# Loading W_o, p and the caches after the second group's x is squared, and one step for v's sums of eight tiles

### What is the reference?

```python
def gmlp_mixer(h, w_uv, v_g, w_s, b_s, w_out):
    z = jax.nn.gelu(h @ w_uv)
    u, v = z[..., :GMLP_HALF], z[..., GMLP_HALF:]     # GMLP_HALF = 3072
    v = rms_norm(v, v_g)
    ...
    s = jnp.einsum('gij,bnjgc->bnigc', ws, vb) + b_s[:, :L].T[None, None, :, :, None]
    y = (u * s.reshape(B, T, GMLP_HALF)) @ w_out
    return y, v

def trunk(...):
    h = x
    for i in range(DEPTH):                            # DEPTH = 2
        n = rms_norm(h, g_mix[i])
        y = attention_mixer(n, ...) if i % 2 == 0 else gmlp_mixer(n, ...)
        h = h + y
        n = rms_norm(h, g_ffn[i])
        h = h + jnp.square(jax.nn.relu(n @ ffn_w1[i])) @ ffn_w2[i]
        gate = jax.nn.sigmoid(rms_norm(h, g_ple[i]) @ ple_w_gate[i])
        h = h + gate * (p[i] @ ple_w_proj[i])
```

### Which lines change?

It has two parts. In GpSimd's program, the loads of both W_o blocks and of the first W_1 block of stage 1 move from the last steps of stage 0 to the place right behind the last square of group 1's x; p and the caches (with the two clearings, "memset", of the sample buffers, which stood at the fourth v tile) move behind the transposes of stage 1's tile 0. In the list of steps, the two "rv" steps of the groups 0 and 1, which stood behind the last "vv", become one step for all eight tiles that stands behind the second "uu". The "rv" of group 2 stays where it is.

```diff
+def rv_tiles(s):
+    return [TPS] if s[2] == 2 else list(range(TPS))
...
-    out += [("rv", st, gi) for gi in range(2)]
     queue = []
     for g in range(8):
         for j in range(3):
             for gi in range(ng):
                 out.append(("uu", st, g, j, gi))
+                if (g, j, gi) == (0, 0, 1):
+                    out.append(("rv", st, 0))
                 queue.append(("sp", st, g, j, gi))
...
 # ScalarE and VectorE, step "rv"
-                tl = tiles_of(*span(st, s[2]))
+                tl = rv_tiles(s)
...
 # GpSimd, load_block
                 if gone == ("g01", 0):
                     load_p(0, 1)
-                elif gone == ("g11", 0):
-                    load_p(1, 0)
-                    pool.dma_start(out=kcz, in_=ckz.rearrange("p b g k -> p b (g k)")).then_inc(kcl, 16)
-                    pool.wait_ge(kvi, 5)
-                    for b4 in range(4):
-                        pool.dma_start(out=vca[:, b4, :, 0:64], in_=cvv[:, b4, :, :]).then_inc(kcl, 16)
                 elif gone == ("g01", 1):
                     load_p(1, 1)
...
         for i in range(NWB, len(WBLOCKS)):
             job = WLAST[WBLOCKS[i - NWB]]
-            after.setdefault(job[:-1] if job[0] == "pg" else job, []).append(i)
+            job = job[:-1] if job[0] == "pg" else job
+            if WBLOCKS[i] in (("wo0", 1), ("wo1", 1), ("a00", 1)):
+                job = ("psq", 1, "n0", 1, 7)
+            after.setdefault(job, []).append(i)
...
-            elif s == ("vp", NST - 1, 0, 3):
+            elif s == ("tr", NST - 1, 0):
+                load_p(1, 0)
+                pool.wait_ge(hs, H["w2", 0, 1, 7, 1])
+                pool.dma_start(out=kcz, in_=ckz.rearrange("p b g k -> p b (g k)")).then_inc(kcl, 16)
+                pool.wait_ge(kvi, 5)
+                for b4 in range(4):
+                    pool.dma_start(out=vca[:, b4, :, 0:64], in_=cvv[:, b4, :, :]).then_inc(kcl, 16)
                 pool.wait_ge(aps, AP["ap", NST - 1, "n0", 0, 7])
                 for i in range(2):
                     pool.memset(pz[i], 0.0).then_inc(pzs, 1)
```

More of the change, by code:

```diff
@@ L543, in tabulate @@
         elif k == "rv":
-            for t in tiles_of(*groups_of(st)[s[2]]):
+            for t in rv_tiles(s):
                 RVD.mark((st, t))
@@ L1347, in dve_program @@
             elif k == "rv":
-                tl = tiles_of(*span(st, s[2]))
-                gi = s[2]
+                tl = rv_tiles(s)
                 for t in tl:
-                    dve.wait_ge(ssqs, SSQ["vv", st, gi, 7, t])
+                    dve.wait_ge(ssqs, SSQ["vv", st, gi_of(st, t), 7, t])
                     dve.reduce_sum(rsv_t[:, t:t + 1], ssq_t[:, t * 8:(t + 1) * 8], axis=AX.X).then_inc(rvd, 1)
```

### Where does the old version spend its time?

The page is one execution under the profiler, slowest core; times in us unless marked ns, Lnnn a source line. Parts: engine busy times, 40 slices in busy tenths (PEclk is TensorE's granted clock), DMA queues, the critical chain, the costliest instruction groups (busy, mean ns, idle before and its releaser), DMA issues.

```text
span 2099.0 us, 34464 instructions; the slowest of 8 cores (2084.0 to 2099.0 us)
## 1 busy us (share of the span) xinstructions
PE 1973.2 (94%) x11764; PEld 1010.2 (48%) x11764; DVE 859.1 (41%) x1744; ACT 750.0 (36%) x1505; POOL 258.5 (12%) x329
## 2 busy tenths in 40 slices
PE   6799999989999999998688999998899999999998
PEld 2454444436554444443255555554565555555554
DVE  3344432364563143226344343226646641343136
ACT  5475320253332333014466533115534322432014
POOL 2112002100001200122201200120000002100110
PEclk9899999999999999999799999999899999999999
DMA  8623443334343644348503334231544325433312
GB/s 178 125 42 61 81 80 60 57 55 82 70 74 68 100 74 73 66 69 201 118 4 69 61 61 79 53 56 31 100 79 91 61 47 95 76 67 61 66 26 91
DMA packets 39233, 157.86 MB, mean 75 GB/s; under 512 B 6280, under 2 KB 10888, under 8 KB 28552
## 3 DMA queue, kind: packets, MB, share of 16 engines
q0 software_dynamic: 22784, 129.05, 35.4%
q1 hardware_dynamic: 16280, 26.60, 4.3%
HBM read 273.66 MB, written 11.80 MB: 136 GB/s over the span
## 4 chain that ended last, share of the span: by engine, by line
PE 82%; DVE 5%; DMA 4%; issue 4%; ACT 4%; POOL 1%; SPq 0%; DVEq 0%; ACTq 0%; POOLq 0%
PE pb L994 22%; PE pb L1004 22%; PE pb L1058 9%; PE pb L1028 8%; PE pb L1036 8%; PE pb L878 3%; DMA yT<-hT 3%; PE pb L1020 2%; PE pb L984 2%; DVE nT L1246 2%; PE pb L906 1%; PE pb L1047 1%; PE pb L914 1%; DMA hT<-xT 1%; PE pb L893 1%
## 5 line engine op out<-in xcount | busy, mean ns | idle before, releaser
L994 PE MATMUL pb<-nT,wr 128*128 128x512 bf16 (+1 forms) x2560 | 472.1, 347 | 0.0
L1004 PE MATMUL pb<-arena,wr 128*128 128x512 bf16 (+1 forms) x2560 | 471.9, 347 | 0.0
L1004 PEld LDWEIGHTS pb<-arena,wr 128*128 128x128 bf16 x2560 | 229.1, 98 | 241.6
L994 PEld LDWEIGHTS pb<-nT,wr 128*128 128x128 bf16 x2560 | 229.1, 98 | 241.3
L1317 DVE TENSOR_TENSOR arena<-ad 128x512 bf16<-128x512 f32 x320 | 191.8, 616 | 283.6 <-ACT ad L1190 283.5
L1190 ACT ACTIVATE ad<-pb 128x512 f32<-128x512 f32 x320 | 163.8, 532 | 299.3 <-PE pb L994 297.7
L1074 ACT ACTIVATE sq<-hT 128x512 bf16<-128x512 f32 (+1 forms) x188 | 105.5, 561 | 372.1 <-DVE hT L1328 349.8
L1036 PE MATMUL pb<-nT,wr 128*128 128x512 bf16 (+1 forms) x960 | 194.8, 350 | 6.2 <-ACT arena L1218 6.2
L1028 PE MATMUL pb<-wr,nT 128*128 128x384 bf16 x1088 | 183.6, 331 | 4.9 <-DVE nT L1246 4.8
L1326 DVE TENSOR_TENSOR tp<-pb,rstd 128x512 f32<-128x512 f32 (+1 forms) x80 | 48.9, 611 | 340.1 <-PE pb L1004 339.9
L1058 PE MATMUL pb<-arena,wr 128*128 128x512 bf16 (+1 forms) x960 | 180.3, 351 | 2.1 <-DVE tp L1374 2.1
(11 more groups left out here) (128 smaller groups left out, 1760.8 us busy)
## 6 DMA issues: line engine op xcount, KB each, us to landing
wr<-w POOLq DMA_DIRECT2D x64, 1024.0 KB, 8.8
wr<-w_v POOLq DMA_DIRECT2D x16, 768.0 KB, 7.1
wr<-w_u POOLq DMA_DIRECT2D x16, 768.0 KB, 6.8
wr<-w_x POOLq DMA_DIRECT2D x16, 768.0 KB, 7.0
hT<-xT SPq DMA_DIRECT2D x32, 256.0 KB, 6.9
wr<-w_g POOLq DMA_DIRECT2D x8, 1024.0 KB, 8.8
yT<-hT SPq DMA_DIRECT2D x32, 256.0 KB, 3.2
wr<-w_q POOLq DMA_DIRECT2D x4, 1024.0 KB, 14.5
```

The costliest lines, as they stand in the source:

```text
L994: ins = pe.matmul(out[:, 0:n], w[:, kc, f % 4 * 128:(f % 4 + 1) * 128], nT[:, kc, t0:t0 + n], start=(kc == 0), stop=(kc == 7))
L1004: ins = pe.matmul(out[:, 0:n], w[:, f, :], hid[:, f, t0:t0 + n], start=(f == 0), stop=(f == 31))
```

### What were the times without the change?

| what | value |
|---|---|
| time, median of 3 runs | 2101.57 us |
| the profiled execution's own time | 2100.02 us |
| its span, slowest core (7) | 2099.0 us |
| spans of the 8 cores | 2084.0 (core 3) to 2099.0 us |
| granted TensorE clock, mean of core 7 | 0.976 |
| PE (TensorE) busy | 1973.2 us, 94% |
| DVE (VectorE) busy | 859.1 us, 41% |
| ACT (ScalarE) busy | 750.0 us, 36% |
| POOL (GpSimd) busy | 258.5 us, 12% |

### Faster or slower?

The kernel now needs 0.82% less time.

The changed kernel takes 2083.69 us (median of 4 runs, 2083.11 to 2085.66); before it was 2101.57 us. The ratio is 0.9918, 95% interval 0.9906 to 0.993: the kernel is 0.8% faster, some 17 to 18 us. In some executions the cores of one die run at a lower clock throughout; those are left out of every median and ratio in this document. The kernel before was timed again with the experiments and then took 2097.59 and 2100.14 us (medians of 11 and 14 executions), against which the changed kernel's 2083.69 is 14 and 16 us less: the size of the win is known to a few us.

The account below looks back on a forecast made before the run. The prediction took TensorE, 94% busy on the slowest core, to bound the kernel. Its terms, 10 + 1.8 + 4 = 16 us, gave about 2086 us, leaned to 2085 for core 7's catch-up, range 2077 to 2093.

Parts of the forecast that it names:

- The loads crowded the DMA queues while x arrived: Start of stage 1: DMA queues saturated, shares 1.09 and 1.25; GpSimd's squares wait for x, TensorE stands still 2.78 and 3.17 us.
- the clearings also leave GpSimd's way: Start of stage 1: moving the clearings as well as the loads frees GpSimd; no size of its own given.
- first term, 10 us: Start of stage 1: with x no longer late, TensorE's standstill and slow clock shrink; 10 us taken of up to 12.
- the 12 us that the prediction had as a bound: Start of stage 1: 26 us spent on some 14 us of TensorE work, so up to 12 us can be won.
- way to the other side: Moved loads collide with attention's start, shorter stall shifts slow clock there: 2106 us; slower by over 0.2% had chance 0.02.
- second term, 1.8 + 4 us: Between v and u: TensorE's waits for ScalarE, 1.80 and 4.37 us; wins 1.8 us in stage 0, 4 in stage 1.
- two banks being emptied ahead of it: Between v and u: with one step behind two u chunks, two banks are emptied first and TensorE's second wait falls away.
- catch-up of core 7: Core 7 lags core 3 by 15 us before and should catch up; forecast leaned from about 2086 to 2085 us.

### Why was the prediction right, and which terms were off?

The forecast was 2085 us within 2077 to 2093, and faster with a chance of 0.94. The kernel took 2083.69 us. Direction, mechanism and total were right. The two terms of the sum, 10 us at the start of stage 1 and 1.8 + 4 us between v and u, were off in opposite ways: the runs show 6.1 to 7.5 us for the first and 8.9 us for the second. That the total came within 2 us is partly luck.

**The main cause.** Two causes add up, and they weigh about the same. One is the single step for v's sums of all eight tiles (the reduction, Ln and Exp, and the scaling), where two stood one behind the other: with GpSimd's part of the change but two steps the kernel took 2092.55 us, 8.9 us above the changed kernel's 2083.69. The other is that the loads of W_o, W_1, p and the caches come later: with the single step but GpSimd's program as before it took 2091.18 us, and with everything changed but the loads 2089.74 us, 7.5 and 6.1 us above. The first two of these times differ by 1.4 us, less than their executions scatter (2089.46 to 2093.85, and 2089.87 to 2094.01 with one of 2119.13), so which cause is the larger isn't shown. Each half alone took 5.0 us (2097.59 - 2092.55) and 6.4 us (2097.59 - 2091.18) off the kernel before; together 11.4 of the 13.9 us between 2097.59 and 2083.69. The missing 2.5 us are less than the medians of the kernel before differ from one timing to another (2097.59 to 2101.57), so the halves act apart as far as can be seen.

**The loads crowded the DMA queues while x arrived (right).** The prediction read this from DMA shares of 1.09 and 1.25 and from squares that wait for x. The DMA view from 985 to 1030 us (columns: count, KB each, median us from issue to landing) shows it by transfer, first core 7 before:

```profile
hT<-xT SPq DMA_DIRECT2D x8, 256.0 KB, 11.6
yT<-hT SPq DMA_DIRECT2D x5, 256.0 KB, 15.1
```

and core 7 after:

```profile
hT<-xT SPq DMA_DIRECT2D x5, 256.0 KB, 4.0
...
yT<-hT SPq DMA_DIRECT2D x2, 256.0 KB, 3.4
```

The stores of y in this window took 15.1 us to land and now take 3.4, and each x chunk waits for such a store before it loads, which takes 4.0 us where it took 11.6. Fewer of them fall into the window after (2 against 5); over all 13 stores from 960 to 1030 us, the median fell from 11.9 to 4.6 us. The Trainium skill, "DMA: Bandwidth & Descriptors", section "Issuing engines are not separate DMA queues", says that transfers started by different engines end up on the same 16 DMA engines and interleave; the trace agrees, since GpSimd's loads slowed SyncE's stores (11.9 us with them, 4.6 without). The prediction added that the clearings also leave GpSimd's way; that was worth nothing. With the clearings alone put back the kernel took 2083.76 us.

**The size of the first term, 10 us, was too large.** On core 7 the stretch from stage 1's first v product of the attention layer to attention's first product fell from 40.2 to 27.5 us, 12.7 us, a little more than the 12 us that the prediction had as a bound. But the next stretch, up to the first W_1 product, grew from 141.5 to 146.6 us on that core. The windows over these stretches, core 7 before and then after, show as much work and a lower clock (PEclk, the third figure from the end):

```profile
1038.40:1179.90 141.50, 118.93 (x1164) 75.95 (x1165) 64.12 (x178) 93.95 (x257) 19.65 (x21) 0.93 0.15 28
```

```profile
1022.30:1168.90 146.60, 123.94 (x1163) 79.39 (x1164) 64.04 (x178) 94.69 (x257) 23.41 (x24) 0.90 0.34 53
```

The mean granted clock falls from 0.928 to 0.895 (0.93 and 0.90 in the rows); 0.072 of 141.5 us is 10.2 us lost before and 0.105 of 146.6 is 15.4 after, which accounts for all of the 5.1 us given back. So 7.6 us are left of 12.7, in line with what the runs show for the loads (7.5 and 6.1). The prediction had this as its way to the other side (slow clock shifted into attention) and took nothing off for it in the sum. It had tied the shift to a collision of the moved loads with attention's start, and the traces speak against that: with the step for v alone, the loads in their old place, two cores take 146.5 us too, one of them (core 4) with a clock of 0.90 and a DMA share of 0.00 in the first 31 us, and with the late loads alone six cores take 141.6 to 143.3. Core 7 is the extreme case: in the mean of the cores the first stretch fell by 5.8 us and attention's grew by 2.9.

**The size of the second term, 1.8 + 4 us, was too small.** The waits themselves were read rightly: 1.80 and 4.37 us for a bank are gone, and spatial products of stage 1 wait 1.80 us for the scaling, where about 2 were forecast. What was undersized is the slow clock behind the stall. In stage 0 the stretch from the first u to the first W_1 product falls by 2 to 3.5 us (181 to 182.6 us before, 179.1 after), in stage 1 by 6.2 us in the mean of the cores (211.3 to 205.1); the prediction had counted 1.8 and 4. Before, on core 7:

```profile
1597.40:1607.40 10.00, 8.10 (x43) 4.29 (x44) 5.58 (x7) 4.97 (x10) 0.00 (x0) 0.66 0.01 2
1703.40:1720.00 16.60, 16.58 (x87) 7.91 (x88) 5.23 (x12) 2.97 (x6) 0.53 (x1) 0.90 0.24 41
```

Around the end of the 4.37 us of standstill the clock was 0.66 for 10 us, a loss of 3.4 us (0.34 x 10), of which 0.5 us fell into the standstill itself (clock 0.88 from 1594.9 to 1599.3 us). What it cost shows in the stretch from the first u to W_out's first product: 116.0 us before and 111.1 after on core 7, 4.9 us less, of which 2.6 are the waits (4.37 - 1.80) and 2.3 the clock. A second dip is 0.90 over 16.6 us where W_out's products begin. From there to the first W_1 product every core took 95.5 us before, while after it seven took 93.8 and one 95.5. The 16 cores of the two kernels with the standstill of 4.37 us all have this dip, of the 48 cores of the six others only 6; what links the two isn't shown. In stage 0 the clock of core 7 was 0.93 over 24 us at that place before (630 to 654 us; so on four of the eight cores) and 1.00 after. In sum 8 to 10 us on a core, and 8.9 in the time. Of its 4 us for stage 1 the prediction gave some 2.4 to the waits and 1.6 to the clock, which is too little for the first dip, and it had no second one.

**The reason given for the second term was half right.** The prediction put the win down to one step and to two banks being emptied ahead of it. With the single step directly behind the last v product, ahead of all of u, the kernel took 2083.08 us, the same. With two steps it took 2092.55 us at that place and 2088.38 us behind the second u chunk. So two banks emptied ahead are worth 4.2 us while there are two steps, and nothing once there is one. The cause is that ScalarE no longer waits for VectorE's first scaling pass, as it did before (core 7, stage 1):

```profile
1592.48 3.81 DVE L1361 TENSOR_SCALAR arena<-arena,rsv 128x3072 bf16<-128x3072 bf16 x4 [2.07 <-ACT rsv L1210]
...
1596.66 0.30 ACT L1208 ACTIVATE rsv<-rsv,epsb 128x4 f32<-128x4 f32 x1 [4.28 <-DVE rsv L1352]
```

Its second Ln stands 4.28 us idle behind that pass of 3.81 us, while TensorE fills the banks that ScalarE has to empty. The Trainium skill, "ScalarE: Activation LUTs", section "Table sets: the hidden batching unit", says that one table set holds both Exp and Ln, so that Ln followed by Exp takes one table load. The traces agree: one load of 1.28 us ahead of Ln and none before Exp. The gelu that follows has a load of 1.28 us of its own. Both kernels pay these two loads once per stage between v and u, so the win is not a saved table load.

**The catch-up of core 7, for which the prediction leaned lower, came.** In the profiled executions its span fell from 2099.0 to 2081.3 us, core 3's only from 2084.0 to 2079.1.

Still open is what makes the clock dip in attention on some cores and not on others that run the same program; no run here isolates it. With the two clearings put back, which lengthens the stretch ahead of attention by only 0.3 us, attention took 143.6 to 144.0 us on seven cores (144.3 to 146.6 in the changed kernel), but that is one profiled execution of each. Which of the moved loads (weights, p or caches) mattered most wasn't tried either.

### What carries over to other kernels?

Where one transfer chain (store, then load into its place) must finish before a stage can go on, keep bulk loads that are needed much later off the queues until the chain is done; here W_o was first used 95 us after even its late issue (1111 against 1016 us), and the early issue cost 6 to 7.5 us. Where two engines hand the same small job back and forth twice, and a long pass stands between the two turns, do the small part of both turns first and the long pass once: the third engine, which waits for the banks, gains its wait and the slow clock behind it. Where the two turns must stay, giving that third engine work ahead of them recovers part of it (4.2 of 8.9 us here). Read such a change on every core, since the slowest one sets the time, and count a stall of TensorE with the slow-clocked stretch that follows it.

### What did the runs show of the hardware?

- A standstill of 4.37 us cost more than its length: the first 16 products behind it took 4.42 us where such 16 take 2.5 us at the full clock, and shortening the standstill by 2.6 us made the stretch 4.9 us shorter. The shorter one of 1.80 us in stage 0 was followed by a full clock (1.00 from 552 to 575 us, core 7).
- The same program ran attention's stretch in 141.6 to 146.7 us on different cores of one execution (the kernel with GpSimd's part alone), at a mean granted clock of 0.93 and 0.90; the clock accounts for the whole difference (10.2 and 15.4 us lost to it). Part of a stall removed ahead of it came back there: 5.1 of 12.7 us on core 7.
- Crowded queues hit the cores unequally: with the early loads the stretch that waits for x took 28.9 to 40.2 us on the eight cores, and 27.5 us on each without them. With the loads alone put back, core 5 took 37.3 us (13 stores of y at a median of 10.9 us to land) and core 3 27.5 us (5.3 us).
